# Sample attention with the page as the weights, the second norm by token groups, and the last product in two token passes

**Trace summary.** One profiled execution on the slowest core, in us unless ns is written; L12 is line 12 of the kernel. 1 busy time (PEld: TensorE's weight loads), 2 busy tenths in 40 slices (PEclk: granted clock), 3 DMA queues, 4 the chain that ended last, 5 costly groups with the idle time before them and its releaser, 6 DMA issues.

```text
span 3040.1 us, 55644 instructions; the slowest of 8 cores (3026.6 to 3040.1 us)
## 1 busy us (share of the span) xinstructions
PE 2736.5 (90%) x21270; PEld 1795.0 (59%) x21270; DVE 786.7 (26%) x1613; ACT 868.8 (29%) x1643; POOL 373.5 (12%) x507
## 2 busy tenths in 40 slices
PE   1299799999999999999999887889999999999993
PEld 0166565665665665556666555556666666666662
DVE  0133144444444443433112111231111111111113
ACT  1224056666666666610111000132001000010121
POOL 1001122222222222211110000000000000000000
PEclk9699899999999999999999889999999999999996
DMA  9977699999999999998876767665564344343335
GB/s 185 189 183 112 120 152 159 151 164 161 163 160 159 153 167 165 154 155 140 137 126 116 121 114 143 157 119 91 106 110 79 69 89 85 70 81 60 67 58 111
DMA packets 92143, 387.68 MB, mean 128 GB/s; under 512 B 9704, under 2 KB 18160, under 8 KB 72432
## 3 DMA queue, kind: packets, MB, share of 16 engines
q0 software_dynamic: 69120, 333.48, 67.8%
q1 hardware_dynamic: 22768, 50.65, 6.0%
HBM read 692.33 MB, written 25.21 MB: 236 GB/s over the span
## 4 chain that ended last, share of the span: by engine, by line
PE 85%; DMA 6%; another core or an unknown queue 3%; DVE 2%; ACT 2%; issue 1%; DVEq 0%; ACTq 0%; SPq 0%; POOL 0%; POOLq 0%
PE bank L435 50%; PE bank L518 7%; PE bank L511 7%; PE bank L526 5%; PE bank L553 4%; DMA arena<-w_mod 2%; PE bank L637 2%; PE bank L648 2%; PE bank L610 2%; PE bank L634 2%; PE bank L586 1%; DMA v_own<-arena 1%; DMA arena<-x_own 1%; DMA arena<-cache_v,arena 1%
## 5 line engine op out<-in xcount | busy, mean ns | idle before, releaser
L435 PE MATMUL bank<-arena 128*128 128x342 bf16 (+2 forms) x10384 | 1531.2, 309 | 2.1 <-DVE arena L1239 2.1
L435 PEld LDWEIGHTS bank<-arena 128*128 128x128 bf16 x10384 | 1005.5, 97 | 510.0 <-issue 6.8
L518 PE MATMUL bank<-arena 128*128 128x256 bf16 (+1 forms) x2176 | 300.1, 274 | 10.1 <-DVE arena L1045 3.5
L511 PE MATMUL bank<-arena 128*128 128x512 bf16 (+2 forms) x1280 | 280.1, 342 | 21.5 <-DVE arena L1010 13.1
L1144 DVE TENSOR_TENSOR arena<-arena 128x512 bf16<-128x512 f32 (+3 forms) x384 | 212.9, 555 | 276.3 <-ACT arena L877 230.1
L877 ACT ACTIVATE arena<-bank 128x512 bf16<-128x512 f32 (+3 forms) x384 | 188.3, 490 | 275.5 <-PE bank L637 154.2
L936 ACT ACTIVATE arena<-bank 128x342 f32<-128x342 f32 x132 | 60.2, 457 | 699.3 <-PE bank L435 699.3
L862 ACT ACTIVATE arena<-bank,arena 128x512 f32<-128x512 f32 (+3 forms) x384 | 221.4, 576 | 118.3 <-PE bank L610 98.6
L518 PEld LDWEIGHTS bank<-arena 128*128 128x128 bf16 (+1 forms) x2176 | 200.2, 97 | 82.3 <-issue 30.9
L867 ACT ACTIVATE arena<-arena 128x512 bf16<-128x512 f32 (+3 forms) x384 | 201.5, 525 | 37.5 <-ACT arena L862 2.6
L1239 DVE TENSOR_TENSOR arena<-bank,arena 128x342 bf16<-128x342 f32 x132 | 68.0, 516 | 543.1 <-PE bank L435 540.1
(11 more groups left out here) (131 smaller groups left out, 1578.0 us busy)
## 6 DMA issues: line engine op xcount, KB each, us to landing
arena<-w_mod POOLq DMA_DIRECT2D x48, 1024.0 KB, 61.1
arena<-w_fi POOLq DMA_DIRECT2D x44, 1024.0 KB, 9.7
arena<-w_fo POOLq DMA_DIRECT2D x32, 704.0 KB, 6.2
arena<-x_own SPq DMA_DIRECT2D x8, 2050.0 KB, 53.0
arena<-w_g POOLq DMA_DIRECT2D x16, 1024.0 KB
arena<-w_ao POOLq DMA_DIRECT2D x24, 512.0 KB, 5.8
k_own<-arena SPq DMA_DIRECT2D x16, 512.5 KB
y_own<-arena SPq DMA_DIRECT2D x16, 512.5 KB, 19.2
```

What stands on the lines that cost most here:

```text
L435: ins = e.matmul(banks[b][:, 0:nw], lhsT=wv[:, k, col * 128:(col + 1) * 128], rhs=src[:, k, n0:n0 + nw], start=(k == 0), stop=(k == nk - 1))
L511: ins = e.matmul(banks[b][:, 0:nw], lhsT=wv[:, k, (h % 2) * 128:(h % 2 + 1) * 128], rhs=src[:, k, n0:n0 + nw], start=(k == 0), stop=(k == ...
L518: ins = e.matmul(banks[b][0:tn, 0:256], lhsT=src[:, k, t0:t0 + tn], rhs=wv[:, k, :], start=(k == 0), stop=(k == KC - 1))
```

**Starting point.**

| | before |
|---|---|
| time, median of 3 runs | 3037.63 us |
| the profiled execution's own time | 3041.66 us |
| its span, slowest core | 3040.1 us |
| spans of the 8 cores | 3026.6 to 3040.1 us |
| TensorE (PE) busy | 2736.5 us (90%) |
| ScalarE (ACT) busy | 868.8 us (29%) |
| VectorE (DVE) busy | 786.7 us (26%) |
| share of TensorE in the chain that ended last | 85% |
| bytes moved by the DMA engines | 387.68 MB |

**Computes.**

```python
mod = (jax.nn.silu(c) @ w_mod + b_mod)[:, None, :]
shift1, scale1, gate1, shift2, scale2, gate2 = jnp.split(mod, 6, axis=-1)
h = rmsnorm(x, g_mix) * (1 + scale1) + shift1
q, k, v, cb, cc, ch, ga, gb = jnp.split(h @ w_in, IN_OFFSETS, axis=-1)
# stick-breaking attention, 16 heads of 128, strictly causal
z = einsum('bqhd,bkhd->bhqk', q, k) * (HEAD_DIM ** -0.5) + bias
log_keep = where(causal, log_sigmoid(-z), 0.0)
suffix = cumsum(log_keep, reverse=True) - log_keep
o_attn = einsum('bhqk,bkhd->bqhd', where(causal, exp(log_sigmoid(z) + suffix), 0.0), v)
o_conv = cb * causal_conv3(cc * ch)
merged = sigmoid(ga) * (o_attn @ w_attn_out) + sigmoid(gb) * (o_conv @ w_conv_out)
x = x + gate1 * (merged @ w_out)
h = rmsnorm(x, g_ffn) * (1 + scale2) + shift2
a, bb = jnp.split(h @ w_ffn_in, 2, axis=-1)
x = x + gate2 * ((silu(a) * bb) @ w_ffn_out)
y = rmsnorm(x, g_final)
```

**Modification.** Eight things change together.

1. A K operation of the sample attention loads each head's 128x128 block of the page as the stationary operand and moves one column of q through it. It moved the page's 128 columns past 32 columns of q before. The scores then lie with positions on the partitions, so the transposes (`turn`) are gone and the prefix sum is made with two f32 matmuls of 256 columns for each chunk.
2. The sample token's v is made by 256 matmuls of one column in place of 128 of 256 columns.
3. The first norm's sum stands after the sixth modulation tile, not after the tenth. x is laid out in DRAM so that each partition reads one stretch.
4. The first eight v outputs of attention have eight staging buffers, where two served all.
5. Four modulation tiles move from the q stage to the gate stage, and those of its second half have four slots, not one.
6. The squares of the second and third norm are added on VectorE and summed by one f32 and one bf16 matmul for each token group.
7. The second norm is applied one token group after the other, and the first four FFN tiles are worked on together, one group at a time.
8. The second half of `ffo` runs over token groups 0 and 1 first and then over group 2. Ten of the 16 weight tiles stay in SBUF between the passes, and six are read again. The output of groups 0 and 1 is stored during the second pass.

```diff
...
-MODS_AT = {1: [16], 3: [17], 5: [18], 6: [19], 7: [28], 8: [29], 9: [30, 31], 10: [32], 11: [33], 12: [34, 35], 13: [36], 14: [37],
-           15: [38, 39]}
+MODS_AT = {0: [16], 1: [17], 3: [18], 4: [19], 5: [24], 7: [25], 8: [26, 27], 9: [28, 29], 10: [30], 11: [31, 32], 12: [33, 34], 13: [35],
+           14: [36, 37], 15: [38, 39]}
 FOUR, THREE, FIVE = (0, 1, 2, 3), (0, 1, 2), (0, 1, 2, 3, 4)
 START = (0, 1, 2, 3, 10, 11, 12, 13)
-RING_G, RING_MOD, RING_AO, RING_CO = (0, 1), (2,), (5, 6, 7), (8, 9)
+RING_G, RING_MOD, RING_MOD_LATE, RING_AO, RING_CO, RING_H2 = (0, 1), (2,), (2, 14, 15, 16), (5, 6, 7), (8, 9), (17, 18, 19, 20, 21)
...
     for i in range(8):
         add("w_q", i, 16, 256, FOUR)
-        if i >= 6:
-            add("w_mod", 12 + 2 * i, 16, 256, FOUR)
-            add("w_mod", 13 + 2 * i, 16, 256, FOUR)
...
-            add("w_mod", m, 16, 256, RING_MOD)
+            add("w_mod", m, 16, 256, RING_MOD if c < MID else RING_MOD_LATE)
...
+        if half == 0:
+            for c in range(KC):
+                add("w_fo", c, HALF, 128, FIVE)
+    last_fi = len(t) - 1
+    for c in range(KC):
+        add("w_fo", KC + c, HALF, 128, RING_H2 if 5 <= c < 10 or c == 15 else FIVE)
+        if 5 <= c < 10:
+            prevs[-1] = (last_fi,)
+    for c in range(KEPT):
+        add("w_fo_again", KC + c, HALF, 128, RING_H2 if c < 4 else FIVE)
...
+            def stat_sum(tag, acc, sq, acc_keys, sq_keys, ns):
+
+                e.wait_ge(s_dve.h, s_dve.at("mean_f"))
+                for key in acc_keys:
+                    e.wait_ge(s_dve.h, s_dve.at(*key))
+                for n in ns:
+                    n0, nw = G3[n]
+                    claim(5 + n)
+                    e.matmul(banks[5 + n][:, 0:nw], lhsT=mean_f, rhs=acc[:, n0:n0 + nw], start=True, stop=False)
+                for key in sq_keys:
+                    e.wait_ge(s_act.h, s_act.at(*key))
+                for n in ns:
+                    n0, nw = G3[n]
+                    e.matmul(banks[5 + n][:, 0:nw], lhsT=mean_b, rhs=sq[:, n0:n0 + nw], start=False, stop=True).then_inc(
+                        s_pe.h, s_pe.tick("stat", tag, n))
+                    freed[5 + n] = (s_act, ("ln", tag, n))
...
-                if i == 9:
+                if i == 5:
...
-                if c >= 12 and c % 2 == 0:
-                    mod(12 + c)
                 if c % 2:
                     done_with("w_q", c // 2)
-                if c >= 12 and c % 2:
-                    mod(12 + c)
...
+                elif kind == "vs":
+                    wv, col = wview(tile_at[("w_v", key[1] // 2)]), key[1] % 2
+                    for k in range(k0, k1):
+                        ins = e.matmul(banks[b][:, 0:1], lhsT=wv[:, k, col * 128:(col + 1) * 128], rhs=hT[:, k, NS:TOK],
...
                     for h in range(H):
-                        ins = e.matmul(banks[6][32 * j:32 * j + 32, m * 128:(m + 1) * 128], lhsT=qblk[:, h, :],
-                                       rhs=page[pg % NPG][:, h * 128:(h + 1) * 128], start=(h == 0), stop=(h == H - 1))
+                        ins = e.matmul(banks[6][:, h * 16 + i:h * 16 + i + 1],
+                                       lhsT=page[pg % NPG][:, h * 128:(h + 1) * 128], rhs=qs[:, h:h + 1], start=True, stop=True)
...
-                    ins = e.matmul(banks[b][:, 0:1], lhsT=m_before, rhs=Ss[:, 511:512], start=True, stop=(c == 0))
-                    if c:
-                        ins = e.matmul(banks[b][:, 0:1], lhsT=m_all, rhs=cum, start=False, stop=True)
-                    ins.then_inc(s_pe.h, s_pe.tick(*op))
-                    freed[b] = (s_dve, ("ncar", c))
-                elif op[0] == "turn":
-                    c = op[1]
-                    e.wait_ge(s_dve.h, s_dve.at("Ws", c))
-                    b = bank(op)
-                    pb = bk(b).bitcast(BF16)
-                    for m in range(4):
-                        ins = e.transpose(out=pb[:, m * 128:(m + 1) * 128], in_=Ws[:, m * 128:(m + 1) * 128], identity=ident_b)
-                    ins.then_inc(s_pe.h, s_pe.tick(*op))
-                    freed[b] = (s_dve, ("wsb", c))
+                    e.matmul(banks[b][:, 0:256], lhsT=tri_f, rhs=LKs[:, :, 1:17], start=True, stop=False)
+                    e.matmul(banks[b][:, 0:256], lhsT=ones_f, rhs=Ps[:, :, 0:16], start=False, stop=True).then_inc(s_pe.h, s_pe.tick(*op))
...
+                    e.wait_ge(s_dve.h, s_dve.at("Ws", c))
                     e.wait_ge(s_pg[pg % NPG].h, s_pg[pg % NPG].at(pg))
...
                     for jj in range(4):
-                        ins = e.matmul(banks[7][32 * jj:32 * jj + 32, :], lhsT=wsb[c % 2][:, m * 128 + 32 * j:m * 128 + 32 * j + 32],
+                        ins = e.matmul(banks[7][32 * jj:32 * jj + 32, :], lhsT=Ws[c % 2].rearrange("p a b -> p (a b)")[:, 16 * i:16 * i + 32],
...
                 else:
-                    single(wv, c % 2, KC, mergedT, G3, ("mix", c), s_dve)
+                    single(wv, c % 2, KC, mergedT, G3[:2], ("mix", c), s_dve)
+                    stat_sum("n2", acc2, sq2, [("acc", "n2", KC - 2)], [("sq", "n2", KC - 1, 0)], [0])
+                    single(wv, c % 2, KC, mergedT, G3[2:], ("mix", c), s_dve, 2)
+                    stat_sum("n2", acc2, sq2, [], [("sq", "n2", KC - 1, 1)], [1])
...
-                if c >= 1:
-                    e.wait_ge(s_act.h, s_act.at("sq", "n2", c - 1))
-                    stat("n2", c - 1, sq2[(c - 1) % 2], [5, 6, 7], G3)
-            e.wait_ge(s_act.h, s_act.at("sq", "n2", KC - 1))
-            stat("n2", KC - 1, sq2[(KC - 1) % 2], [5, 6, 7], G3)
...
+            first = [(kind, j) for j in range(2) for kind in ("ffa", "ffb")]
+            wfirst = [weights("w_fi", j) for j in range(2)]
+            for kind, j in first:
+                bank((kind, j, 0))
             for k in range(KC):
...
+                e.wait_ge(s_act.h, s_act.at("h", "n2", 0, k))
+                for kind, j in first:
+                    n0, nw = G3[0]
                     col = 0 if kind == "ffa" else 128
-                    ins = e.matmul(banks[bank_of[(kind, 0, n)]][:, 0:nw], lhsT=wv[:, k, col:col + 128], rhs=hT2[:, k, n0:n0 + nw],
+                    ins = e.matmul(banks[bank_of[(kind, j, 0)]][:, 0:nw], lhsT=wfirst[j][:, k, col:col + 128], rhs=hT2[:, k, n0:n0 + nw],
                                    start=(k == 0), stop=(k == KC - 1))
                     if k == KC - 1:
...
+                if k == 9:
+                    stat_sum("n2", acc2, sq2, [], [("sq", "n2", KC - 1, 2)], [2])
+            for n in range(3):
+                if n:
+                    e.wait_ge(s_act.h, s_act.at("h", "n2", n, KC - 1))
+                if n == 2:
+                    e.wait_ge(s_dve.h, s_dve.at("shs", "n2"))
+                for j in range(0 if n else 2, HEADJ):
+                    wv = weights("w_fi", j)
+                    single(wv, 0, KC, hT2, G3[n:n + 1], ("ffa", j), s_act, n)
+                    single(wv, 1, KC, hT2, G3[n:n + 1], ("ffb", j), s_dve, n)
+                    if n == 2:
+                        done_with("w_fi", j)
+                if n:
+                    mod(39 + n)
...
+                    for c in range(KC):
+                        wv = weights("w_fo", c)
+                        single(wv, 0, HALF, gT, G3, ("ffo", 0, c), s_dve)
+                        done_with("w_fo", c)
+
+
+            use_ring([0, 1, 2, 3, 4])
+            for c in range(KC):
+                wv = weights("w_fo", KC + c)
+                single(wv, 0, HALF, gT, G3[:2], ("ffo", 1, c), s_dve)
+                if c < KEPT:
+                    done_with("w_fo", KC + c)
+            for i, c in enumerate(SECOND):
+                name = "w_fo_again" if c < KEPT else "w_fo"
+                wv = weights(name, KC + c)
+                single(wv, 0, HALF, gT, G3[2:], ("ffo", 1, c), s_dve, 2)
+                done_with(name, KC + c)
+                if i == 1:
+                    stat_sum("n3", acc3, sq3, [("acc", "n3a", KC - 2)], [("sq", "n3a", KC - 1)], [0, 1])
+            stat_sum("n3", acc3, sq3, [("acc", "n3b", KC - 2)], [("sq", "n3b", KC - 1)], [2])
...
+            def last_square(n):
+                n0, nw = G3[n]
+                e.wait_ge(s_dve.h, s_dve.at("mix", KC - 1, n))
+                e.activation(out=sq2[:, n0:n0 + nw], in_=xT[:, KC - 1, n0:n0 + nw], func=AF.Square).then_inc(
...
+                square(sq2, sqf2, acc2, "n2", c, c, ("mix", c, "s"), 0, TOK)
+            last_square(0)
+            inv_root(rstd2, "n2", [("stat", "n2", 0)], [5, 6, 7], [0])
+            last_square(1)
+            normed(0, 0, 4)
+            last_square(2)
+            normed(0, 4, KC)
+            inv_root(rstd2, "n2", [("stat", "n2", 1)], [5, 6, 7], [1])
+            inv_root(rstd2, "n2", [("stat", "n2", 2)], [5, 6, 7], [2])
+            normed(1, 0, KC)
+            for j in range(HEADJ):
+                silu(j, 0)
+            normed(2, 0, KC)
+            for n in (1, 2):
+                for j in range(HEADJ):
```

(103 more changed lines are left out.)

311 lines of the change are left out of this document (163 added, 148 removed).

**Estimate beforehand.** TensorE was taken to bound most of the kernel, with DMA already full in attention. The terms 20 + 20 + 38 + 10 + 12 + 10 + 27 gave a 137 us gain, to 2900 us, range 2845 to 2955 us.

**Outcome.** Faster: a run takes 5.5% less time than it did.

The changed kernel took 2869.93, 2871.92, 2875.99 and 3245.39 us, with a median of 2873.95 us, where the kernel before took 3037.63 us. A further run took 2862.42 us. The ratio is 0.945, with a 95% interval of 0.9411 to 0.9489. The profiled execution took 2869.93 us, with a span of 2868.4 us.

What follows compares the result with a forecast made beforehand.

Steps and rivals of the forecast that it cites:

- the gates: Gate stage: most of the 56.4 us spent waiting for modulation weights goes; 38 us gained, as x is read again then.
- The first products of attention: At the first v outputs: eight buffers and the absence of four early modulation tiles gain 20 us.
- The tail: At the end: of 51 us almost without TensorE work half stays, as two thirds of output leave earlier; 27 us.
- The discount for x: In the gates: x is read again just then, so 38 us were taken of the 56.4 us of waits.
- The start: At the kernel's start: limited by bytes that stay, so a gain of 10 us.
- Attention: In attention: K and v work falls about 76 and 10 us, but TensorE waits for pages; about 20 us gained.
- Second norm and statistics: Second norm, idle 13 of 28 us, gains 12 us by groups; about 90 statistics matmuls fall away for 10 us.

**Why the prediction fell short.**

The prediction was a gain of 137 us, to 2900 us; the kernels' times differ by 163.7 us and the traces by 171.7 us. The direction and the range (2845 to 2955 us) were right. The step that failed is a term of the sum: of 56.4 us of waits for modulation weights in the gates only 38 us were taken, and the stretch gave 63.3 us. Two smaller terms, the first products of attention and the tail, were too small as well, and the norm with its statistics was too large by 8 us.

- **The main cause of the outcome, and the term most mis-sized: the gates.** In the second part of the gates the modulation tiles had one slot in SBUF, so where two followed each other TensorE stood still for the whole load of the second: 56.4 us in three waits. I took 38 us of that, because x is read again then. The stretch from the end of attention to the output product lost 63.3 us (603.5 to 540.2 us). All of the 56.4 us are gone, and TensorE is busy 6.9 us less (545.86 to 538.98 us), although four more tiles stand here. With one slot put back in the changed kernel, this stretch alone took 659.7 us, with 110.0 us of waits for modulation weights at six places, and the whole kernel took 2955.94 to 2967.94 us. I had priced the wait, but not the slow clock that it brings (0.88 over 250 us before, 1.00 after). The discount for x was wrong too: in the next stage, the output product, TensorE waits 2.0 us for a bank that VectorE frees late, and not once for its weights. The reading of x lay in the waits that the change removed, not behind them. It begins near the last pair of tiles, and that wait was 28.1 us beside 14 us for each of the others before, and 41.2 us beside 11 to 15.5 us with one slot put back.
- **The first products of attention: 20 us forecast, 32.4 us measured, and half of the reason wrong.** I had put this to the two staging buffers and to the four modulation tiles together. With two buffers put back the stretch took 68 us in the median, against 64.5 us with eight and 96.9 us before. So beside the other edits the buffers are worth 4 us. That is not their price in the kernel before: there TensorE waited 13.1 us for a copy of VectorE that stood behind the v copies, and 2 to 9 us with two buffers put back. With a K matmul that moves 128 columns again the stretch took 67.3 us, which makes 3 us for the narrow one. The rest must come from the other edits that touch the stretch: four modulation tiles of 1 MB less in front of the k and v weights (VectorE's waits for v stores were 34.2 us before and 18.1 us in that run, with the same two buffers), and the other order and form of the sample token's v. These were not taken apart.
- **The tail: 27 us forecast, 32.0 us measured.** The mechanism held. With all rows stored at the end the tail took 44.8 us in place of 19.1 us, so early stores are 26 us of it, and their bytes found room beside the six reloaded tiles.
- **The start: 10 us forecast, 14.4 us measured.** Not tested alone.
- **Attention: 20 us forecast, 16.8 us measured, the mechanism shown, the close number in part luck.** The step was that cheaper K operations meet DMA engines that are already full. At full clock TensorE's work in attention fell by 88 us (898.03 to 810.14 us), near the 86 us that I had taken. With half of the page bytes attention took 830.1 us. With full pages it took 866.9 us on the same chip, with 23.5 us of page waits and 13.9 us more of busy time for the same matmuls at a clock of 0.98. On the chip of the profile it took 905.2 us, with 51.9 us of page waits and 20 us more of busy time at 0.96. The lower clock I had not seen. What is left of the 88 us differs by core and by chip: 15 to 34 us core by core in the profiles, and some 54 us between the median of the eight cores before and that on the other chip (920.5 and 866.5 us).
- **Second norm and statistics: 12 + 10 us forecast, 11.9 + 2.0 us measured.** The two stretches do not part the two causes, since half of the statistics matmuls stood in the first. In the program 84 of them fall away, and in both stretches together TensorE is busy 12.3 us less. Its waits for the norm fell from 13.0 to 2.9 us. So the two terms together were about right, and 8 us were lost elsewhere. The largest part is a new wait at 1965 us: the first four FFN tiles are worked on together and their slots come free only with the last token group, so the next tile is not there in time, and the granted clock from 1960 to 2000 us is 0.91.

```profile
PE bank L450 <- DMA arena<-w_fi: 5.5, 1, 5.5
```

**What to carry to other kernels.**

Look for the place where TensorE waits for a load that had no slot to go to, while the DMA share is below one (0.73 here): further slots there take only room in SBUF, and they returned more than anything that made TensorE's work cheaper. Where the DMA share is already 1.00, price the saving of an engine only up to the bytes; and where it does run into them, count the clock as well as the waits. Store what is finished while another token group is still being computed: the last bytes left at 188 GB/s here, and nothing else ran beside them.

**What the runs showed of the hardware.**

**Short waits lower the clock of the work around them.** Attention of the changed kernel, two slices of 100 us, the first with long page waits and the second with almost none:

```profile
500.00:600.00 100.00, 85.56 (x755) 53.49 (x754) 38.01 (x77) 59.87 (x120) 22.17 (x25) 0.95 1.04 160
600.00:700.00 100.00, 98.27 (x900) 64.00 (x899) 46.02 (x96) 70.37 (x144) 25.18 (x28) 1.00 1.01 162
```

The granted clock here is a mean over its two levels, 1.2 and 2.4 GHz: TensorE idled 14 of the first 100 us, and part of the time was at the lower one. The Trainium skill, "TensorE: Matmul & The Clock Gate", Part 1 (the HAM clock gate), says that a monitor sets the clock by how busy TensorE has been recently. This trace agrees, with 0.95 beside 14.44 us idle and 1.00 beside 1.73 us.

**A core can also lose its clock without being idle.** In the kernel with the wide K matmul, core 7 over 200 us and over two slices of them, and core 0 over the same 200 us:

```profile
800.00:1000.00 200.00, 195.29 (x1446) 126.47 (x1445) 74.11 (x154) 113.39 (x230) 39.88 (x43) 0.84 0.95 147
...
875.00:900.00 25.00, 25.00 (x200) 15.93 (x198) 8.18 (x17) 13.13 (x22) 6.49 (x7) 0.81 0.84 139
900.00:925.00 25.00, 25.00 (x161) 14.11 (x160) 10.12 (x20) 13.92 (x32) 5.15 (x6) 0.81 1.02 142
```

```profile
800.00:1000.00 200.00, 198.51 (x1723) 134.73 (x1722) 86.87 (x180) 133.94 (x275) 48.82 (x53) 1.00 1.03 170
```

Core 7 has a single page wait of 4.7 us in there, and yet did 277 matmuls less. In four slices of 25 us one after another, from 850 to 950 us, its granted clock was 0.81, while TensorE was busy without a gap. Core 6 was as slow, the other cores were not, and what brought it on stays open. It made attention of these two cores 44 to 49 us longer than the median of the others, 885.8 us, more than some of the parts measured here.

**A 32-column K operation cost more than its columns.** TensorE in order of time around one K operation of 16 matmuls, with the matmul of an attention step in front of it: before, with the wide matmul on all 128 columns, and after the change.

```profile
620.37 0.33 PE L610 MATMUL bank<-arena 128*128 128x384 bf16 x1
620.63 1.07 PE L553 MATMUL bank<-arena 128*32 128x128 bf16 x16
621.63 0.46 PE L511 MATMUL bank<-arena 128*128 128x342 bf16 x2
```

```profile
639.45 0.38 PE L631 MATMUL bank<-arena 128*128 128x512 bf16 x1
639.66 1.06 PE L586 MATMUL bank<-arena 128*128 128x128 bf16 x16
640.56 0.71 PE L545 MATMUL bank<-arena 128*128 128x256 bf16 x5
```

```profile
639.91 0.38 PE L631 MATMUL bank<-arena 128*128 128x512 bf16 x1
640.12 0.54 PE L586 MATMUL bank<-arena 128*128 128x1 bf16 x16
640.53 0.92 PE L545 MATMUL bank<-arena 128*128 128x256 bf16 x7
```

From its start to that of the next group the operation took 1.00 us on 32 columns, 0.90 us on 128 columns with as many columns moved, and 0.41 us with one column moved. Before it, a matmul of 384 columns held its place for 0.26 us, which is more than the 0.21 us that one of 512 columns takes in the later kernels. This goes the same way as attention of 885 us with the wide K matmul against 922 us before, but that difference holds other edits too, as the sample token's v, whose matmuls were busy for 16.7 us of attention before. The Trainium skill, "TensorEngine Tiling (Array Packing)", Key Properties, has the rule that a change of the tiling mode drains TensorE; the 0.26 us agree with it, but no run here changed the mode alone.
